# Squares for the query and key norms: from ScalarE to GpSimd, column sums one block later

**Profile.** How to read it: one execution, slowest core, us unless ns; L and a number is a source line. 1 busy time by engine, 2 the same in 40 slices (tenths; PEclk the granted TensorE clock), 3 DMA queues, 4 the chain that set the end, 5 groups by cost and what they waited for, 6 DMA issues and landing times.

```text
span 2503.8 us, 57525 instructions; the slowest of 8 cores (2489.4 to 2503.8 us)
## 1 busy us (share of the span) xinstructions
PE 2210.8 (88%) x20340; PEld 1239.8 (50%) x20340; DVE 1271.6 (51%) x2657; ACT 1255.1 (50%) x2517; POOL 650.4 (26%) x1023
## 2 busy tenths in 40 slices
PE   3889678888978999999979996798889799999997
PEld 2544356666744444444445343566666344444443
DVE  3778667766556222211257885776665541122122
ACT  3778567777943111211157874787879221121111
POOL 1201136555530220011012112465555112201100
PEclk9999889899989999999989997999989899999998
DMA  5412000000037773346341110000000766624422
GB/s 122 125 18 34 2 2 11 7 7 11 7 81 235 126 114 89 110 76 107 113 133 43 27 26 2 7 7 11 7 7 11 220 150 116 104 101 93 76 59 84
DMA packets 65847, 167.80 MB, mean 67 GB/s; under 512 B 8992, under 2 KB 9120, under 8 KB 64800
## 3 DMA queue, kind: packets, MB, share of 16 engines
q0 software_dynamic: 40176, 77.85, 19.6%
q1 hardware_dynamic: 25392, 86.27, 10.2%
HBM read 208.37 MB, written 33.55 MB: 97 GB/s over the span
## 4 chain that ended last, share of the span: by engine, by line
PE 66%; DVE 15%; issue 7%; ACT 6%; DMA 3%; POOL 2%; DVEq 1%; SPq 1%; ACTq 0%; POOLq 0%
PE ps L434 63%; DVE s_gacc L448 5%; DMA s_oxt<-x 2%; ACT s_gacc L437 1%; DMA s_cbf<-cbf 1%; ACT s_gxbuf L437 1%; DVE s_tmpo L440 1%; DVE s_sm L440 1%; ACT s_gq L437 1%; ACT s_PT L437 1%; DVEq L59 1%; DVE s_gMD L440 1%; DVE s_QK L1108 1%; DVE s_gkbg L440 1%; DMA s_n_xt<-x 1%
## 5 line engine op out<-in xcount | busy, mean ns | idle before, releaser
L434 PE MATMUL ps<-s_hT,s_fwgu 128*128 128x512 bf16 x2816 | 612.4, 381 | 4.1 <-DVE s_hT L440 4.1
L437 ACT ACTIVATE s_PT<-ps 128x512 bf16<-128x512 f32 (+1 forms) x928 | 500.3, 589 | 132.4 <-PE ps L434 125.6
L434 PEld LDWEIGHTS ps<-s_hT,s_fwgu 128*128 128x128 bf16 x2816 | 276.4, 98 | 339.4 <-issue 9.9
L434 PE MATMUL ps<-s_QK 96*128 96x512 bf16 (+3 forms) x1088 | 349.1, 347 | 4.7 <-ACT s_PT L437 3.6
L437 ACT ACTIVATE s_fsgt<-ps 128x512 bf16<-128x512 f32 x176 | 105.2, 598 | 484.6 <-PE ps L434 484.6
L434 PE MATMUL ps<-s_Vtok,s_PT 128*128 128x65 bf16 x3296 | 249.3, 198 | 44.5 <-DVE s_QK L1108 17.6
L434 PEld LDWEIGHTS ps<-s_Vtok,s_PT 128*128 128x128 bf16 x3296 | 202.8, 101 | 140.6 <-issue 76.4
L1597 POOL DMA_DIRECT2D s_fwgu<-wg x88 | 47.0, 534 | 762.6 <-PE ps L434 758.3
L448 DVE SCALAR_TENSOR_TENSOR s_gacc<-s_gxbuf,s_convw,s_gacc 128x512 f32<-128x512 f32 x288 | 214.0, 750 | 44.1 <-ACT s_gacc L437 16.9
L434 PE MATMUL ps<-s_hT,s_pwb 128*128 128x512 bf16 x1024 | 234.7, 379 | 1.6 <-DMA s_pwb<-wfm 1.6
L440 DVE TENSOR_TENSOR s_factTb<-ps,s_fsgt 128x512 bf16<-128x512 f32 x112 | 77.5, 692 | 309.3 <-PE ps L434 309.3
(11 more groups left out here) (222 smaller groups left out, 3524.0 us busy)
## 6 DMA issues: line engine op xcount, KB each, us to landing
s_fwgu<-wg POOLq DMA_DIRECT2D x88, 256.0 KB, 5.0
s_fwgu<-wu POOLq DMA_DIRECT2D x88, 256.0 KB, 5.8
s_oxt<-x SPq DMA_DIRECT2D x32, 512.0 KB, 9.3
x2s<-s_ox2t SPq DMA_DIRECT2D x32, 512.0 KB, 6.2
s_fx2t<-x2s SPq DMA_DIRECT2D x32, 512.0 KB, 4.2
out<-s_fx3t SPq DMA_DIRECT2D x32, 512.0 KB, 2.9
s_pxt<-x SPq DMA_DIRECT2D x22, 512.0 KB, 4.8
s_fwd<-wd POOLq DMA_DIRECT2D x44, 256.0 KB, 6.9
```

Source lines behind the costliest of these rows:

```text
L434: return e.matmul(out, lhsT, rhs, start=start, stop=stop, skip_group_check=skip)
L437: return e.activation(out=out, in_=in_, func=func, **kw)
```

**Starting point.**

- time, median of 3 runs: 2506.4 us (2505.25 to 2636.46)
- profiled execution, its own time: 2505.66 us
- its span, slowest core: 2503.8 us (cores 2489.4 to 2503.8)
- TensorE busy: 2210.8 us (88%)
- VectorE busy: 1271.6 us (51%)
- ScalarE busy: 1255.1 us (50%)
- GpSimd busy: 650.4 us (26%)
- granted TensorE clock, mean: 0.951

**Computes.**

```python
GDN_HEADS = 4
GDN_HEAD_DIM = 128
GDN_CONV = 4

def l2norm(x):
    return x * lax.rsqrt(jnp.sum(x * x, axis=-1, keepdims=True) + RMS_EPS)

def gdn_mixer(qkv, z, b, a, conv_w, a_log, dt_bias, norm_g):
    B, T = qkv.shape[0], qkv.shape[1]
    qkv = jax.nn.silu(causal_depthwise_conv(qkv, conv_w)).astype(jnp.float32)
    q, k, v = jnp.split(qkv, 3, axis=-1)
    q = l2norm(q.reshape(B, T, GDN_HEADS, GDN_HEAD_DIM))
    k = l2norm(k.reshape(B, T, GDN_HEADS, GDN_HEAD_DIM))
...
```

**Patch.** The square of each query and key block is made by a multiplication on GpSimd instead of an activation on ScalarE. GpSimd does the square of block n - 3 ahead of the halo of block n. TensorE makes the column sums of block n - 4 behind the matmuls of block n, where it was n - 3. Buffers and data types are the same.

```diff
--- before.py
+++ after.py
@@ -813,11 +813,20 @@
 
 
     def pool_gproj(e, s):
+        def squares(n):
+            g_act.wait_ge(e, ("silu", s, n))
+            if n >= 2:
+                g_pe.wait_ge(e, ("sumsq", s, n - 2))
+            feature = gq[:, n // 4, n % 4 * 512:n % 4 * 512 + 512]
+            tt(e, sqb[n % 2][:], feature, feature, ALU.mult).then_inc(*g_pool.up(("sq", s, n)))
+
         p_pool.wait_ge(e)
         for cg in range(12):
             for tb in range(4):
                 n = 4 * cg + tb
                 b = tb % 2
+                if 3 <= n < 35:
+                    squares(n - 3)
                 if n >= 2:
                     g_dve.wait_ge(e, ("conv", s, n - 2))
                 if tb == 0:
@@ -842,7 +851,7 @@
         def sums(n):
             if n == 0:
                 p_dve.wait_ge(e, ("cum", s))
-            g_act.wait_ge(e, ("sq", s, n))
+            g_pool.wait_ge(e, ("sq", s, n))
             for i4 in range(4):
                 col = ((n % 4) * 4 + i4) * 8 + n // 4
                 m_ = mm(e, ps[5][:, col:col + 1], sqb[n % 2][:, i4 * 128:(i4 + 1) * 128], ones_bf[:, 0:1], True, True)
@@ -861,8 +870,8 @@
             for kc in range(8):
                 m_ = mm(e, ps[p % 5][:], gwb[w % 4][:, kc * 128:(kc + 1) * 128], hT[:, kc, tb * 512:(tb + 1) * 512], kc == 0, kc == 7)
             m_.then_inc(*g_pe.up(("p", s, cg, tb)))
-            if 3 <= n < 35:
-                sums(n - 3)
+            if 4 <= n < 36:
+                sums(n - 4)
             if 34 <= n < 48:
                 vtok_transposes(n - 2)
         vtok_transposes(46)
@@ -890,10 +899,6 @@
             g_dve.wait_ge(e, ("conv", s, n))
             if cg < 8:
                 act(e, gq[:, cg, tb * 512:(tb + 1) * 512], acc[b][:], AF.Silu).then_inc(*g_act.up(("silu", s, n)))
-                if n >= 2:
-                    g_pe.wait_ge(e, ("sumsq", s, n - 2))
-                g_act.wait_ge(e)
-                act(e, sqb[b][:], gq[:, cg, tb * 512:(tb + 1) * 512], AF.Square).then_inc(*g_act.up(("sq", s, n)))
             else:
                 if n >= 34:
                     g_pe.wait_ge(e, ("vT", s, n - 2))
```

**Outcome.** The edit cost 1.0% of the run time.

The kernel with the change takes 2532.69 us (median), the kernel before 2505.82 us beside it. The ratio is 1.0104, with a 95% interval of 1.0087 to 1.0121: slower by about 26 us, where 11 us less was forecast. One of the four runs of each kernel took over 100 us longer than the others (the changed kernel's with the cores of one die at a granted clock near 0.83), and ratios and intervals here leave such runs out. In the profiled executions the granted clock hardly differs (0.947 to 0.951 on the eight cores, 0.951 to 0.953 before), so the time has to be looked for in the work.

What follows compares the result with a forecast made beforehand. VectorE was to set the pace at 2.42 us a block, TensorE's floor 2.45; 2.67 falling to likely 2.5 over 64 blocks saves 11 to 14 us, a little lost to uneven blocks: 2495 us, 11 less, range 2487 to 2508.

Steps and rivals of the forecast that it cites:

- ScalarE's square is on the path, and without it VectorE and TensorE set the pace at 2.45 us a block: Query and key blocks: square takes ScalarE 630 ns, delaying copies VectorE awaits; without it 2.67 falls to 2.45 us at best.
- VectorE's waits for other engines: Delta rule's projections, 160 to 240 us: 7.3 of VectorE's 14.2 us idle, about 5 of them for ScalarE's scaled copy.
- the sum: Query and key blocks: 2.67 falls to 2.5 us likely, 0.17 to 0.22 us times 64 blocks, 11 to 14 us gained.
- GpSimd is nearly idle, takes on 1.04 us a block, and nothing behind it is urgent: Query and key blocks: nearly idle GpSimd adds about 1.04 us each; the halo copy is wanted only one block later.
- The column sums one block later do no harm: TensorE in the query and key blocks: sums come later, but five banks let it stay ahead; no cost counted.
- VectorE's instructions keep their length beside GpSimd: Mixing stage: VectorE's 691 ns operations stay between 676 and 693 ns beside GpSimd, evidence against slowed taps, though they read PSUM.
- The other side: Convolution taps beside squares: shared SBUF reads cost VectorE 0.5 us a block, about 20 us lost, 2526 us; no separate chance.

**Why the prediction was wrong.**

**The main cause.** The slowdown comes from GpSimd's square and VectorE's convolution taps holding each other up when the square reads SBUF and the tap reads two tensors there. In the changed kernel the taps' mean rose from 751 to 955 ns between 160 and 240 us, with single ones at 1341 and up to 1834 ns, and the squares' mean was 1355 ns instead of the 1040 ns of their own. Over the 80 taps of that stretch this is 16.3 us, or 0.60 us for each of its 27 squares. With the squares left out the kernel took 2492.5 us; with two fills of GpSimd in each square's place, which read nothing, it took 2495.1 us with no tap over 753 ns from 170 to 230 us; with the squares kept and the taps reading PSUM and one SBUF tensor, 2489.7 us (one run), with taps of at most 753 ns and squares at a median of 1041 from 160 to 230 us. Only squares that read SBUF beside taps that read two tensors in SBUF give 2532.7 us.

The Trainium skill says so too, on its page "SBUF — State Buffer", section "Who interferes with whom": a VectorE instruction with two SBUF inputs contends with a GpSimd instruction that reads SBUF, and not with one that only writes it. All of these runs agree with that rule. The same page of the Trainium skill, in "SBUF: two separate sides", calls the shared port pair an exclusive lock that the instruction that starts first holds to its end. The traces agree only in part, and the measurement decides. A tap that started at 203.2 us, 0.79 us before the end of a running square, was lengthened by 0.59 us and not by 0.79. And a tap of 1834 ns that had started 0.22 us ahead of its square was lengthened by 1.08 us, while the square of 1.06 us was not held.

**Step by step.**

- "ScalarE's square is on the path, and without it VectorE and TensorE set the pace at 2.45 us a block." Right. With the squares left out a block took 2.44 us (86 taps in 70 us), and the kernel 2492.5 us, 0.6% less than before (ratio 0.994, 0.9923 to 0.9957). One reading under it was slightly off: it put VectorE's waits for other engines at 7.3 us of 80, where its row names 4.7 and 2.0, and nothing in the sum hangs on that. The forecast of 2495 us was, in effect, the time of the kernel with a square that costs nobody anything.
- "GpSimd is nearly idle, takes on 1.04 us a block, and nothing behind it is urgent." Right as to GpSimd's own schedule: with fills that take as long (two of 524 ns) at the same place the time stayed at 2495.1 us. This was a count of GpSimd's time alone, and not of what its reads do to VectorE.
- "The column sums one block later do no harm." Right within the noise. With that half of the change alone the ratio was 1.0002 (0.9973 to 1.0032), and the query and key blocks kept their time (88.4 us against 88.6), while the value blocks behind them took 44.2 us on one core instead of 43.3. In the changed kernel TensorE waits 11.6 us of 80 for the squares; VectorE, busy 74.4 of these 80 us, waits for no other engine in them, so this wait sets no pace there.
- "VectorE's instructions keep their length beside GpSimd." Wrong, and this is the step that failed. The sum put the interference at nothing, because a VectorE operation of the mixing stage kept between 676 and 693 ns while GpSimd was in use. The prediction noted that it reads PSUM and leaned on it all the same. That operation reads one tensor in PSUM and one in SBUF; the convolution's taps read two in SBUF. The evidence was of the other kind of instruction, and the run with the taps read from PSUM shows that this is the very difference that counts.
- The other side was named: GpSimd and VectorE read SBUF together and the taps slow by 0.5 us a block, ending at 2526 us. Measured is 3.00 us a block against 2.44 without contention, 0.56 us more, and 2532.7 us. The mechanism was right in its outline; it did not have the condition of two tensors in SBUF, nor that the square is held as well. Its size was supposed and not worked out from a row, so that it came close is in part luck. The range ended at 2508 us and so left this rival out altogether.

**The sum.** Without the squares' interference the query and key blocks of the two sequences take 82.0 and 81.8 us, 12.9 us less than before; with it, 98.7 and 98.3 us, 33.2 us more than that. The value blocks add about 3.3 us (44.8 and 44.4 instead of 42.8 and 43.1); no tap is stretched in them, and they start behind an idle TensorE and, on the core looked at, with 3.6 us at a granted clock of 0.50. The kernel gained some 13 to 15 us and paid about 37 of the 40 us between 2492.5 and 2532.7 in this stage; where the last 3 to 4 us lie is not settled by the runs.

**What the profile before could have told.** GpSimd's halo copy moves 3 elements of each partition and has, from 160 to 240 us of the kernel before, these lengths:

```profile
L827 POOL COPY s_gxbuf<-s_gxbuf x22: 185/185/707, 162.0 to 238.2; 128x3 f32<-128x3 f32 x22
```

Same instruction, 185 or up to 707 ns. The timeline says which is which:

```profile
205.79 0.51 POOL L827 COPY s_gxbuf<-s_gxbuf 128x3 f32<-128x3 f32 x1 [2.83 <-DVE s_gacc L448]
208.17 0.18 POOL L827 COPY s_gxbuf<-s_gxbuf 128x3 f32<-128x3 f32 x1 [1.86 <-ACT s_gacc L437]
```

The first one starts while VectorE works through six taps without a pause (203.14 to 207.97 us), the second in a pause between taps (207.97 to 208.28). A copy of 3 elements that takes 0.3 us longer beside a running tap is the conflict in small, seen from GpSimd's side, ahead of any change. With the taps reading PSUM and one SBUF tensor the same copy took 187 to 189 ns in all 21 cases from 160 to 230 us.

**What to carry to other kernels.**

Before work is moved to an idle GpSimd, look at what VectorE runs at that moment: if its instructions read two tensors from SBUF and the moved one reads SBUF, part of the time of the moved work is added to VectorE's (here 0.56 us a block for a square of 1.04 us), and it is no gift where VectorE is next to the bound. A spread in the length of one fixed GpSimd instruction (here 185 to 707 ns) is a sign of it, and evidence that two engines don't disturb each other only counts for instructions with operands in the same memories as the ones at hand. In the profile such a conflict shows as longer instructions on both engines and not as a wait: compare mean and longest with the median.

**What the runs showed of the hardware.**

- Two tensors in SBUF or one in SBUF and one in PSUM make no difference to a scalar_tensor_tensor of 128x512 float32 by itself: 751 and 750 ns.
- GpSimd's fills (median 524 ns, longest 551, for 128x512 bf16) run beside such taps with none of these over 753 ns, even with GpSimd busy 41.2 of 60 us.
- The blocking goes both ways: a square that meets a running tap takes about 1.49 us instead of 1.04, and a tap that meets a running square about 1.34 us instead of 0.75. The longest tap, 1834 ns, ran beside a square of 1.06 us that came directly behind GpSimd's issuing of a DMA and was not held itself; why is open.
- A halo copy of 3 elements on GpSimd takes 185 ns in VectorE's pauses and 513 to 707 ns when it starts into a tap that reads two tensors in SBUF; beside taps that read PSUM and one SBUF tensor it stays at 187 to 189 ns.
- The granted clock of TensorE was 0.50 (1.2 GHz) from 253.5 to 257.1 us of the changed kernel, behind 3.99 us of idle time, and 1.00 from 239.0 to 243.0 us on the same core of the kernel before, where TensorE had been idle 1.41 us.
